# Two transformer blocks in float32 on one core: another order of work in the opening

## The diff under test

In the order of the diff: x_rms_done gives the counts for the new order of the square sums. The loads of the parameter rows are issued behind the loads of q and k. The square sums of x tiles 1 and 3 are made by VectorE instead of ScalarE. ScalarE empties q and k and splits unit 3 before decay step 4 instead of 6, and splits unit 4 before step 7 instead of behind the eviction of GA. The small loads of GpSimd are issued behind the last tile of x. TensorE makes 11 additional products of the identity by itself among the transposes and 8 ahead of LR, in places that are written later. The products with whi of the q and k tiles are made straight after LR, those with wlo behind the first four decay products; decay products 4 and 5 stand behind the first GA tile, 6 and 7 behind the second. The number of products of q, k and decay is unchanged.

```diff
...
@@ -400,6 +401,10 @@
 
+        def x_rms_done(t):
+
+            return (3, 5, 8, 10)[t]
+
         def nth(n):
 
             return n * KT
@@ -555,12 +560,13 @@
             for t in range(TT):
                 sp.dma_start(xnat[:, t, :], xn[t]).then_inc(s_x_in[t], 16)
             sp.dma_start(wlr[:, :, :], kview(w_in, C_LR, LR)).then_inc(s_lr_in, 16)
-            sp.wait_ge(s_vrow_zero, 3)
-            for name, r in ROWS:
-                row_load(sp, name, r)
 
             def head_loads(h, u):
                 load_pair(u, 0, w_in, C_Q + h * DK, C_K + h * DK)
+                if isinstance(u, int):
+                    sp.wait_ge(s_vrow_zero, 3)
+                    for name, r in ROWS:
+                        row_load(sp, name, r)
                 load(u + 1, 1, kview(w_in, C_GA + h * 256, 256))
                 load(u + 2, 0, kview(w_in, C_V + h * DV, 256))
                 load(u + 3, 1, kview(w_in, C_R + h * DV, 256))
@@ -674,14 +680,15 @@
             nc.scalar.preload_act_table_set(LN_EXP)
             act.wait_ge(s_consts, 1)
             for t in range(TT):
-                act.wait_ge(s_x_in[t], 16)
-                if t > 0:
-                    act.wait_ge(s_x_rms, 3 * t - 2)
-                A(nsq[:, :, :].rearrange("p a n -> p (a n)"), xnat[:, t, :], ACT.Square,
-                  accum_out=xss[:, t:t + 1]).then_inc(s_x_rms, 1)
-                act.wait_ge(s_x_rms, 3 * t + 1)
+                if t % 2 == 0:
+                    act.wait_ge(s_x_in[t], 16)
+                    A(nsq[:, :, :].rearrange("p a n -> p (a n)"), xnat[:, t, :], ACT.Square,
+                      accum_out=xss[:, t:t + 1]).then_inc(s_x_rms, 1)
+                    act.wait_ge(s_x_rms, x_rms_done(t) - 2)
+                else:
+                    act.wait_ge(s_x_sq, t // 2 + 1)
                 A(xrs[:, t:t + 1], xss[:, t:t + 1], ACT.Ln, bias=eps_col[:, :], scale=1.0 / DM).then_inc(s_x_rms, 1)
-                act.wait_ge(s_x_rms, 3 * t + 2)
+                act.wait_ge(s_x_rms, x_rms_done(t) - 1)
                 A(xrs[:, t:t + 1], xrs[:, t:t + 1], ACT.Exp, scale=-0.5).then_inc(s_x_rms, 1)
                 if t == 0:
                     act.wait_ge(s_col_mm, 1)
@@ -714,9 +721,11 @@
                     A(dst[:, :], acc[b][:, :], ACT.Copy, scale=sc).then_inc(s_acc_free[b], 1)
 
             for i in range(8):
-                if i == 6:
+                if i == 4:
                     head_evict_qk(0)
                     split_hi(act, 3, 0)
+                if i == 7:
+                    split_hi(act, 4, 1)
                 act.wait_ge(s_up_mm, i + 1)
                 if i > 1:
                     act.wait_ge(s_la, i - 1)
@@ -792,7 +801,6 @@
                 split_hi(act, v + h * 4, (v + 1) % 2, lin=first_tile(v - 1) + h * 8, head=True)
 
             head_evict_ga(0)
-            head_split(0, 2)
             head_evict_v(0)
             head_split(0, 3)
             head_evict_r(0)
@@ -1212,9 +1220,23 @@
                 low(KT - 1)
 
-            for t in range(TT):
-                dve.wait_ge(s_x_rms, 3 * t + 3)
+            def x_square(t):
+                dve.wait_ge(s_x_in[t], 16)
+                V.tensor_tensor_reduce(out=nht[:, :, :].rearrange("p a n -> p (a n)"), in0=xnat[:, t, :],
+                                       in1=xnat[:, t, :], scale=1.0, scalar=0.0, op0=ALU.mult, op1=ALU.add,
+                                       accum_out=xss[:, t:t + 1]).then_inc(s_x_sq, 1)
+
+            def x_normalise(t):
+                dve.wait_ge(s_x_rms, x_rms_done(t))
                 V.tensor_scalar(xnat[:, t, :], xnat[:, t, :], xrs[:, t:t + 1], None, ALU.mult).then_inc(s_x_n, 1)
+
+            x_square(1)
+            x_normalise(0)
+            x_normalise(1)
+            dve.wait_ge(s_x_sq, 1)
+            x_square(3)
+            x_normalise(2)
+            x_normalise(3)
             dve.wait_ge(s_cols, 1)
             for k in range(KT):
                 dve.wait_ge(s_norm_hi, k + 1)
@@ -1739,12 +1761,12 @@
             nc.gpsimd.memset(relb[:, :], 1.0).then_inc(s_vrow_zero, 1)
 
             pool.wait_ge(s_vrow_zero, 3)
-            pool.dma_start(relb[0:N_BUCKETS, :], inp["rel_bias_2"]).then_inc(s_bias_src, 16)
-            pool.dma_start(hot[:, :], inp["hot"]).then_inc(s_bias_src, 16)
+            pool.wait_ge(s_x_in[TT - 1], 16)
             for c in range(P // LR):
                 pool.dma_start(wup[c * LR:c * LR + RANK, 0, :], inp["w_decay_up_fwd"][0]).then_inc(s_wup_in, 16)
                 pool.dma_start(wup[c * LR + RANK:(c + 1) * LR, 1, :], inp["w_decay_up_bwd"][0]).then_inc(s_wup_in, 16)
-            pool.wait_ge(s_x_in[TT - 1], 16)
+            pool.dma_start(relb[0:N_BUCKETS, :], inp["rel_bias_2"]).then_inc(s_bias_src, 16)
+            pool.dma_start(hot[:, :], inp["hot"]).then_inc(s_bias_src, 16)
             pool.dma_start(mask_src[:, :, :], inp["masks"]).then_inc(s_mask_src, 16)
             e = inp["edge"]
             pool.dma_start(edge[:, :, :].rearrange("p g c -> p (g c)"),
@@ -1827,7 +1849,14 @@
             pe.wait_ge(s_id_in, 16)
             pe.wait_ge(s_gain_in, 16)
             nc.tensor.transpose(M[0][:, 0:KT], grow[:, :], ident[0:KT, 0:KT]).then_inc(s_col_mm, 1)
+
+            def keep_clock(bank, n):
+
+                for _ in range(n):
+                    mm(bank[:, L - P:], ident[:, :], ident[:, :], start=True, stop=True, skip_group_check=True)
+
             for t in range(TT):
+                keep_clock(x_bank(KT - 1), (9, 0, 2, 0)[t])
                 pe.wait_ge(s_x_n, t + 1)
                 for k in range(KT):
                     if t == 0 and k == 4:
@@ -1841,6 +1870,8 @@
             pe.wait_ge(s_lr_in, 16)
             b, _, _ = TL(U_LR, 0)
             strips = P // LR
+            pe.wait_ge(s_norm_lo, 1)
+            keep_clock(acc[b], 8)
             for m in range(KT // strips):
                 pe.wait_ge(s_norm_lo, (m + 1) * strips)
                 for h in (hhi, hlo):
@@ -1849,6 +1880,26 @@
                         last = mm(acc[b][c * LR:(c + 1) * LR, :], wlr[:, k, :], h[:, k, :].bitcast(f32),
                                   start=(m == 0 and h is hhi), stop=(m == 1 and h is hlo), skip_group_check=True)
             last.then_inc(s_acc_full, 1)
+
+            def first_hi(bank, j):
+
+                for k in range(KT):
+                    h = whi[:, 0, k * 2 * P + j * P:k * 2 * P + (j + 1) * P]
+                    mm(acc[bank][:, :], h, hhi[:, k, :], start=(k == 0), stop=False)
+                    mm(acc[bank][:, :], h, hlo[:, k, :], start=False, stop=False)
+
+            def first_lo(bank, j):
+
+                for k in range(KT):
+                    lo = wlo[:, 0, k * 2 * P + j * P:k * 2 * P + (j + 1) * P]
+                    last = mm(acc[bank][:, :], lo, hhi[:, k, :], start=False, stop=(k == KT - 1))
+                last.then_inc(s_acc_full, 1)
+
+            b_q, _, _ = TL(U_HEAD, 0)
+            b_k, _, _ = TL(U_HEAD, 1)
+            pe.wait_ge(s_unit_hi, U_HEAD + 1)
+            first_hi(b_q, 0)
+            first_hi(b_k, 1)
             pe.wait_ge(s_rows_in, 12 * 16)
             nc.tensor.transpose(M[1][:, 0:P], vrow[:, :], ident[:, :]).then_inc(s_col_mm, 1)
             pe.wait_ge(s_bias_src, 32)
@@ -1862,11 +1913,7 @@
 
                 tile(U_HEAD, c, c // 2 % 2, j, 8, h)
 
-            for i in range(8):
-                if i == 4:
-                    pe.wait_ge(s_unit_lo, U_HEAD + 1)
-                    head_tiles(0, 0, 0)
-                    head_tiles(0, 1, 1)
+            def decay(i):
                 if i == 1:
                     pe.wait_ge(s_cols, 2)
                 if i == 2:
@@ -1875,6 +1922,12 @@
                     pe.wait_ge(s_la, i - 3)
                 mm(M[i % 4][:, :], wup[:, i // 4, (i % 4) * P:(i % 4 + 1) * P], lrT[:, :], start=True, stop=True)\
                     .then_inc(s_up_mm, 1)
+
+            for i in range(4):
+                decay(i)
+            pe.wait_ge(s_unit_lo, U_HEAD + 1)
+            first_lo(b_q, 0)
+            first_lo(b_k, 1)
 
             def gla_scores(g):
@@ -1962,7 +2015,12 @@
                     pe_part(b, 1, 0, KT // 2, KT)
                 else:
                     head_tiles(h, 2, 0)
+                    decay(4)
+                    decay(5)
                 head_tiles(h, 3, 1)
+                if not gla:
+                    decay(6)
+                    decay(7)
                 if gla:
                     gla_kv(g)
                 pe.wait_ge(s_unit_lo, h * 4 + U_HEAD + 3)
```

More of the change, by code:

```diff
@@ L257, in build @@
         s_x_rms = sem("x_rms")
+        s_x_sq = sem("x_sq")
         s_ada_sum = sem("ada_sum")
```

## What the kernel has to compute

```python
# x: (512, 1024) float32; two blocks follow one another, the first opens so:
h = rmsnorm(x, norm_mix)                       # x * rsqrt(mean(x*x) + 1e-6) * g
proj = h @ w_in                                # (1024, 5664), float32
q, k, v, r, lr_f, lr_b, u, g_a, g_b = split(proj)
log_a_f = log_sigmoid(lr_f @ w_decay_up_fwd + b_decay_fwd) / 16    # rank 16 -> 512
log_a_b = log_sigmoid(lr_b @ w_decay_up_bwd + b_decay_bwd) / 16
# gated linear attention per head (4 heads), both directions, with q, k, v, log_a
# pooling branch, merge with sigmoid(g_a), sigmoid(g_b), output projection
# feed-forward; then a second block (dilated attention, HGRN2), final norm
```

## The kernel as it stood

| | before |
|---|---|
| median of 3 runs | 1384.79 us |
| lowest to highest | 1382.82 to 1385.35 us |
| profiled execution, its own time | 1384.5 us |
| span of the profile | 1382.4 us |
| TensorE matmul busy | 1340.1 us, 97% |
| VectorE busy | 756.8 us, 55% |
| ScalarE busy | 573.9 us, 42% |
| GpSimd busy | 516.1 us, 37% |
| granted TensorE clock, mean | 0.991 |

### One profiled run, no edit

One profiled execution on the slowest core, in us unless ns is written; L12 is line 12 of the kernel. 1 busy time (PEld: TensorE's weight loads), 2 busy tenths in 40 slices (PEclk: granted clock), 3 DMA queues, 4 the chain that ended last, 5 costly groups with the idle time before them and its releaser, 6 DMA issues.

```text
span 1382.4 us, 21039 instructions
## 1 busy us (share of the span) xinstructions
PE 1340.1 (97%) x8106; PEld 1093.8 (79%) x8106; DVE 756.8 (55%) x1226; ACT 573.9 (42%) x776; POOL 516.1 (37%) x130
## 2 busy tenths in 40 slices
PE   7999999999999999999999989999999999999997
PEld 4888888788887888888778867777887777888885
DVE  4642451664557888888822262334677877402553
ACT  7543343452243222222322255555454565533233
POOL 5332423334443444444344413324243344334341
PEclk9999999999999999999999999999999999999998
DMA  6222312214235455454423342332222222223221
GB/s 191 64 83 87 91 56 66 92 62 167 92 92 136 134 145 145 136 139 127 114 84 104 103 106 77 86 96 61 63 61 82 70 61 68 86 92 110 74 92 61
DMA packets 201731, 133.22 MB, mean 96 GB/s; under 512 B 4599, under 2 KB 197864, under 8 KB 201686
## 3 DMA queue, kind: packets, MB, share of 16 engines
q1 hardware_dynamic: 200390, 130.29, 32.2%
q10 hardware_dynamic: 848, 1.60, 0.3%
q0 software_dynamic: 448, 0.71, 0.2%
HBM read 130.46 MB, written 2.12 MB: 96 GB/s over the span
## 4 chain that ended last, share of the span: by engine, by line
issue 71%; POOL 17%; PE 9%; ACT 1%; DMA 1%; POOLq 0%; DVE 0%; SPq 0%; ACTq 0%
POOL wlo L447 16%; PE acc L469 2%; PE acc L471 2%; PE acc L470 2%; DMA xnat<-in_x_dram 1%; PE acc L1794 1%; PE acc L1793 1%; PE acc L1795 1%; ACT hhi L692 0%; ACT whi L443 0%; PE mid L2270 0%; POOLq L1766 0%; DVE wlo L1507 0%; POOLq L446 0%; PE acc L1835 0%
## 5 line engine op out<-in xcount | busy, mean ns | idle before, releaser
L447 POOL TENSOR_TENSOR wlo<-raw,whi 128x2048 fp32r<-128x2048 f32 (+1 forms) x109 | 502.9, 4614 | 828.6 <-ACT whi L443 828.6
L469 PE MATMUL acc<-hhi,whi 128*128 128x512 f32 x944 | 377.9, 400 | 2.3 <-POOL wlo L447 1.1
L470 PE MATMUL acc<-hlo,whi 128*128 128x512 f32 x944 | 368.4, 390 | 0.0
L471 PE MATMUL acc<-hhi,wlo 128*128 128x512 f32 x944 | 368.4, 390 | 0.0
L443 ACT ACTIVATE whi<-raw 128x2048 fp32r<-128x2048 f32 (+1 forms) x110 | 203.4, 1849 | 47.2 <-PE acc L471 42.4
L469 PEld LDWEIGHTS acc<-hhi,whi 128*128 128x128 f32 x944 | 177.7, 188 | 43.0 <-issue 5.9
L470 PEld LDWEIGHTS acc<-hlo,whi 128*128 128x128 f32 x944 | 177.8, 188 | 39.0 <-issue 3.6
L471 PEld LDWEIGHTS acc<-hhi,wlo 128*128 128x128 f32 x944 | 177.5, 188 | 37.5
L1434 DVE TENSOR_TENSOR ada<-ada 128x512 f32<-128x512 f32 x24 | 108.9, 4538 | 0.8
L478 PE MATMUL acc<-hhi,whi 128*128 128x512 f32 x224 | 93.7, 418 | 6.8 <-POOL wlo L447 6.8
L480 PE MATMUL acc<-hhi,wlo 128*128 128x512 f32 x224 | 88.7, 396 | 0.0
(11 more groups left out here) (375 smaller groups left out, 2136.1 us busy)
## 6 DMA issues: line engine op xcount, KB each, us to landing
raw<-in_w_in_dram SPq DMA_DIRECT2D x56, 512.0 KB
raw<-in_w_in_dram SPq DMA_DIRECT2D x26, 1024.0 KB
raw<-in_w_ffn_in_dram SPq DMA_DIRECT2D x44, 512.0 KB
ada<-in_w_ada_dram SPq DMA_DIRECT2D x24, 512.0 KB, 3.8
raw<-in_w_ffn_out_dram SPq DMA_DIRECT2D x16, 704.0 KB
raw<-in_w_out_dram SPq DMA_DIRECT2D x8, 1024.0 KB
xnat<-in_x_dram SPq DMA_DIRECT2D x8, 512.0 KB, 7.0
raw<-in_w_branch_gla_dram SPq DMA_DIRECT2D x4, 1024.0 KB
```

The lines of the kernel that those rows point to most:

```text
L447: nc.gpsimd.tensor_tensor(wlo[:, slot, 0:n], raw[:, slot, 0:n], whi[:, slot, 0:n].bitcast(f32), ALU.subtract).then_inc(s_unit_lo, 1)
L469: nc.tensor.matmul(acc[bank][:, :], h, xh[:, k, :], start=(k == 0), stop=False)
L470: nc.tensor.matmul(acc[bank][:, :], h, xl[:, k, :], start=False, stop=False)
L471: last = nc.tensor.matmul(acc[bank][:, :], lo, xh[:, k, :], start=False, stop=(k == nk - 1))
```

## A guess before measuring

After the opening TensorE, 97% busy, was taken to set the end. Gains of 0.3 (x tiles), 1.1 (clock) and 0.8 us (r tile's wait) sum to 2.2, so 1384.8 us becomes 1382.6, between 1380.2 and 1384.8.

## On the chip

Change in run time: +0.41%.

| | before | after |
|---|---|---|
| median | 1383.47 us (5 runs) | 1389.38 us (5 runs) |
| lowest to highest | 1382.30 to 1385.35 us | 1388.18 to 1391.41 us |
| profiled execution, its own time | 1384.5 us | 1390.73 us |
| span of the profile | 1382.4 us | 1388.9 us |

The changed kernel is slower: the ratio is 1.0041, with a 95% interval of 1.0030 to 1.0052, or 5.9 us between the medians. The prediction was 1382.6 us, between 1380.2 and 1384.8; it was worked out from 1384.8 us, the median of the first three of the five runs before. One of 22 later runs of the kernel before, made beside the experiments, took 2710.08 us and enters no ratio.

A forecast was written before the change was run, and what follows sets the result against it.

The forecast's parts named there:

- the new order of the q, k and decay products costs nothing: On TensorE: the number of products is unchanged and no wait for wlo shows at the q tile, so no gain counted.
- the r tile's wait gets shorter: Ahead of the r tile: its 1.1 us wait for wlo shrinks since its split comes earlier; counted as 0.8 us gained.
- the opening's gains reach the end: After the opening TensorE, 97% busy, sets the end, so what the first 60 us give back arrives nearly whole.
- The x tiles: Opening transposes: earlier x only starts the train sooner, and VectorE's square sum delays normalising tile 0; 0.3 us gained.
- The clock ahead of the low-rank product: Between 20 and 25 us, clock 0.77: added products bridging the gap give back half of 2.3, about 1.1 us.
- the strongest way to a slower kernel: Late decay chain: GpSimd and VectorE contention stretches it 4 us, the r tile waits for its bank; about 1386.5 us.

## Review

### Why the prediction was wrong

The prediction was 1382.6 us, 2.2 us less than its 1384.8 before; the medians were 1383.47 us before and 1389.38 after, 5.9 us more. The main cause: the r tile of the first head (the last of its products, behind q, k, the gates and v) had to wait 5.7 us for a PSUM bank with a gate tile in it. ScalarE emptied the gate tiles only behind the end of the decay chain, eight steps of ScalarE and VectorE that follow the decay products, and the change made that chain end at 66.6 instead of 56.6 us. TensorE's clock fell to 1.2 GHz in the wait. With two small ScalarE instructions that depend on the chain's end put behind the evictions, and everything else of the change kept, the kernel took 1381.54 us instead of 1389.38.

Two steps failed: that the new order of the q, k and decay products costs nothing, and that the r tile's wait gets shorter.

Point by point:

- That the opening's gains reach the end, since TensorE sets the end at 97% busy: right, and for losses too. TensorE was 3.2 us late at the start of the r tile and 1.8 more behind its first nine products, and the next long pieces of the chain of work that ended last were 5.0 us late. With the two ScalarE instructions moved, the r tile began 2.3 us earlier than before and the kernel took about 2.4 us less. Further on in the profiled pair the shift is 3.9 us at 830 and 6.5 us behind 985 us and at the end (in that chain 834.33 against 830.42 and 991.62 against 985.15); the granted clock dips at other moments in the two there, and no run isolated that.
- The x tiles, counted at 0.3 us: 0.9 us, three times as much. hhi began at 13.41 instead of 14.31 us, though VectorE did make the square sum first and normalised the first tile at 7.18 instead of 6.43 us. The prediction had read the 1.77 us between two groups of transposes as TensorE's own pace, so that earlier x could only start them sooner. In the changed kernel the same two groups, behind the added products, begin 0.88 us apart (12.16 and 13.04): the time between them halved. Four transposes of the third tile took 0.91 us up to the next four before (11.97 to 12.88) and 0.44 after (12.16 to 12.60), so it is TensorE's pace that changed. The profile lists the granted clock as 1.00 around them in both kernels, and no run removed the added products alone, so why the pace changed is not shown.
- The clock ahead of the low-rank product, counted at 1.1 us: 0.9 us, about right. From its second half to the work behind it took 2.7 us before (20.54 to 23.26) and 1.9 us after (19.62 to 21.48), with a granted clock from 20 to 25 us of 0.77 before and 1.00 after. Together the two terms put TensorE 1.8 us ahead, where 1.4 had been counted.
- That the new order of the q, k and decay products counts for nothing, since their number is the same and TensorE showed no wait for wlo, the low part of the weights, at the q tile: this is the first step that failed. It removed no wait, but it had a cost, on other engines. The transpose of the parameter rows, the bias products and the first decay product were put behind 7.4 us of high products, ScalarE sat idle for 6.96 us, and the decay chain began at 34.21 instead of 28.65 us. The prediction looked for waits that the new order removes and not for what it delays. With only the high products ahead taken out of the changed kernel, the time was 1382.6 us; with only the high products ahead put into the kernel before, it was 1393.3 us against 1383.7, where TensorE lost the time in waits for the chain ahead of decay products 4 to 7 (4.7 us) and in the low clock around them.
- The r tile's wait, counted as a gain of 0.8 us: this is the second step that failed. The wait went from 1.1 to 5.7 us, a loss. The prediction saw that the eviction of the gate tiles stands behind the decay chain, and named this as the strongest way to a slower kernel, with 4 us of contention and 1386.5 us (1382.6 plus 4 is 1386.6), but gave slower by over 0.2% a chance of only 0.05. The chain's own length did grow by 4.5 us (from 27.9 to 32.4); the later start of 5.6 us was in no term. It had the chain late for the decay products behind the gate tiles; in the changed kernel ScalarE never waited for those (its 3.78 us wait ahead of the last step but one was for VectorE). They do hold the chain up once it starts early: with the high products ahead taken out, ScalarE waited 3.90 and 3.29 us for them, and the chain ended at 61.2 us. In the changed kernel the chain grew longer because it had two long meetings with GpSimd instead of one: beside one subtraction for wlo a scan of 1.22 us took 5.52, and beside the next a subtract of 0.69 us took 4.45. That second subtraction runs inside the chain because its unit is split earlier, which is what the gain of 0.8 us had been counted on.
- Removing that second meeting alone gained nothing. With GpSimd made to wait for the chain's end, the chain took 28.7 us from its first step to its end instead of 32.4, but a 128x8 operation behind it then took 4.52 us, and the kernel took 1390.2 us. The hold-up had moved to the next operation of VectorE with two inputs in SBUF.
- The gain that had been forecast was there, behind the wait: with the two ScalarE instructions moved, the kernel was about 2.4 us faster than the kernel before, where 2.2 had been counted. That the two numbers are so close is in part luck, since the x term was three times its count.

The page "SBUF — State Buffer" of the Trainium skill, section "Who interferes with whom", says that a VectorE instruction with two SBUF inputs contends with a GpSimd instruction that reads SBUF, and calls contention for the port pair that the two engines share "an exclusive lock". The traces here agree: VectorE's subtract, scan and 128x8 operation took 4.45, 5.52 and 4.52 us instead of 0.69, 1.22 and 0.17, and each ended between 0.03 and 1.1 us behind the end of GpSimd's subtraction, as if it had begun only then.

What remains open: how much of the loss is the clock. The changed kernel's nine products at 0.43 instead of 0.23 us come to about 1.8 us in the trace. With the wait filled by 25 products that compute nothing that is used, the clock stayed at 1.00 and the median fell by 0.9 us, while the intervals overlap. The effects of the order of the loads, of the square sums on two engines and of the added products in the opening were not separated.

### What to carry to other kernels

When products are pulled ahead on the engine that sets the end, look at what they push back: a short product that starts a long chain on other engines should go first, however little it is worth to TensorE. Ask of each PSUM bank what its eviction stands behind in ScalarE's program, not only when its data are ready; here two 0.2 us instructions in front of an eviction, one of which waited for another engine's chain, cost 7.8 us. And when GpSimd work is moved earlier, look at which VectorE operations with two SBUF inputs it will now meet.

### What the runs showed of the hardware

- A VectorE operation of 128x8 elements took 4.52 us instead of 0.17 when it began 0.02 us after the start of a 4.51 us GpSimd subtraction, and one of 128x512 took 4.45 us instead of 0.69 beside a subtraction of 4.62 us. So here the delay followed GpSimd's operation and not the size of VectorE's. TENSOR_TENSOR_SCAN was held up like TENSOR_TENSOR (5.52 us instead of 1.22).
- TensorE's granted clock fell to 1.2 GHz in an idle stretch of 5.7 us, and the first nine products behind it took 0.43 us each instead of 0.23. With products of the identity by itself running through the stretch it stayed at 2.4 GHz.
